# The first projection block multiplied tile by tile inside the norm phase

### Which function is being tuned?

```
h = rms_norm(x, norm_mix)              # x * rsqrt(mean(x*x) + eps) * g
z = h @ w_in                           # (1152, 2048) @ (2048, 6144): [B | C | x_in | q | k | v]
a = B * causal_dwconv3(C * x_in)
o = differential attention of q, k, v over the caches, then a norm per head
x = x + concat(a, o) @ w_out
x = x + hierarchical_moe(rms_norm(x))  # 2 of 32 experts per token
y = rms_norm(x)
```

### Which lines change?

Block 0 of the first chunk is no longer multiplied as one block of 384 columns behind tiles 3, 4 and 5. Each of its three tiles is multiplied by itself, 128 columns at a time: half of tile 0 behind the transposes of tile 1, the other half and all of tile 1 behind those of tile 2, and tile 2 behind those of tile 3. Nothing is multiplied behind tiles 4 and 5. Block 1 and block 2 stay as they were. Besides, ScalarE takes a root of the constant `eps` before it waits for the first tile of x.

```diff
+        EARLY = {1: ((0, range(0, HALF)),), 2: ((0, range(HALF, KT)), (1, range(KT))), 3: ((2, range(KT)),)}
...
                 act.wait_ge(ident_ready, 2)
+                act.activation(warm[:], c.eps[:], ACT.Sqrt)
                 one_ahead(act, root, keep_hi)
...
                     pe.wait_ge(turned, 4 * t + 4)
                     pe.sem_inc(x_done[s], 1)
+                    for tile, ks in EARLY.get(t, ()):
+                        pe.wait_ge(lo_done, 4 * (tile + 1) + 1)
+                        tile_products(pe, tile, ks, z, hT_hi, hT_lo)
                     b = t // SL - 1
-                    if b >= 0:
+                    if b >= 1:
                         pe.wait_ge(lo_done, 4 * SL * (b + 1) + 1)
                         first_products(pe, b, PIECES[t % SL], z, hT_hi, hT_lo)
...
+    def tile_products(pe, t, ks, z, x_hi, x_lo):
+
+        cols = slice(t * P, (t + 1) * P)
+        out = z[:, 0, cols]
+        for k in ks:
+            if k % HALF == 0:
+                pe.wait_ge(split[k // HALF], 2)
+            pe.matmul(out, w_hi[:, k, :], x_hi[:, k, cols], start=(k == 0), stop=False)
+            pe.matmul(out, w_hi[:, k, :], x_lo[:, k, cols], start=False, stop=False)
+            mm = pe.matmul(out, w_lo[:, k, :], x_hi[:, k, cols], start=False, stop=(k == KT - 1))
+        if k == KT - 1 and t == SL - 1:
+            mm.then_inc(z_done[0], 1)
```

More of the change, by code:

```diff
@@ L121, in phase_norm @@
         small = x[0:19, 0, 0:DC]
-        load, split_half, _, first_products, _, _, first_counts = chunks_of_weights
+        load, split_half, _, first_products, tile_products, _, _, first_counts = chunks_of_weights
         w = io.w_in.rearrange("(h k p) n -> h p k n", h=2, p=P)
         PIECES = (range(0, 5), range(5, 10), range(10, KT))
+        EARLY = {1: ((0, range(0, HALF)),), 2: ((0, range(HALF, KT)), (1, range(KT))), 3: ((2, range(KT)),)}
         tp = mem.enter_context(nc.psum_tensor("n_tp", [P, 4, 512], F32))
@@ L135, in phase_norm @@
         lw = mem.enter_context(nc.sbuf_tensor("n_lw", [P, 8], F32))
+        warm = mem.enter_context(nc.sbuf_tensor("n_warm", [P, 1], F32))
         with nc.Block() as block:
@@ L301, in first_products @@
             mm.then_inc(z_done[b], 1)
-    return load, split_half, products, first_products, z_done, z_kept, (*split, half0_used, *z_done, *z_kept)
+    def tile_products(pe, t, ks, z, x_hi, x_lo):
[9 more added lines that the diff above has]
+            mm.then_inc(z_done[0], 1)
+    return load, split_half, products, first_products, tile_products, z_done, z_kept, (*split, half0_used, *z_done, *z_kept)
 def phase_project(c, hT_hi, hT_lo, z, chunks_of_weights, first_keys, keys_loaded):
@@ L322, in phase_project @@
         tp = mem.enter_context(nc.psum_tensor("p_tp", [P, NB, 512], F32))
-        load, split_half, products, _, z_done, z_kept, _ = chunks_of_weights
+        load, split_half, products, _, _, z_done, z_kept, _ = chunks_of_weights
         zeroed, step = sem("p_zeroed"), sem("p_conv_step")
```

### What did one profiled run look like?

One profiled execution on the slowest core, in us unless ns is written; L12 is line 12 of the kernel. 1 busy time (PEld: TensorE's weight loads), 2 busy tenths in 40 slices (PEclk: granted clock), 3 DMA queues, 4 the chain that ended last, 5 costly groups with the idle time before them and its releaser, 6 DMA issues. The chain is left out here.

```text
span 3649.7 us, 51076 instructions
## 1 busy us (share of the span) xinstructions
PE 3378.6 (93%) x18429; PEld 2959.6 (81%) x18430; DVE 1667.7 (46%) x1742; ACT 1291.5 (35%) x1581; POOL 839.7 (23%) x689
## 2 busy tenths in 40 slices
PE   7999999999999887988999959999999999999990
PEld 7999999999999865656888847878888778778770
DVE  5211112100111146871021167558888858856677
ACT  4000000000000034660011037557878757746572
POOL 2223222222222211224445531101111111101010
PEclk9999999999999989998999969999999999999995
DMA  4112111212222292116344459769999969967798
GB/s 153 59 53 66 59 53 53 76 62 74 85 79 66 85 335 75 60 40 225 122 155 143 132 180 361 263 251 343 359 366 357 373 244 371 357 242 251 270 337 355
DMA packets 340683, 692.65 MB, mean 190 GB/s; under 512 B 23034, under 2 KB 150954, under 8 KB 329983
## 3 DMA queue, kind: packets, MB, share of 16 engines
q1 hardware_dynamic: 290340, 586.79, 45.3%
q10 hardware_dynamic: 37163, 66.14, 4.9%
q0 software_dynamic: 13104, 38.69, 3.0%
HBM read 638.29 MB, written 97.28 MB: 202 GB/s over the span
## 5 line engine op out<-in xcount | busy, mean ns | idle before, releaser
L1876 DVE TENSOR_TENSOR e_w_lo<-expert_raw,e_w_hi 128x2048 fp32r<-128x2048 f32 x388 | 872.5, 2287 | 254.7 <-ACT e_w_hi L1788 228.4
L1788 ACT ACTIVATE e_w_hi<-expert_raw 128x2048 fp32r<-128x2048 f32 x388 | 744.5, 1919 | 301.0 <-PE e_gu L1702 252.0
L280 PE MATMUL p_z<-hT_hi,p_w_hi 128*128 128x384 f32 x2256 | 755.0, 335 | 1.6 <-DVE p_xs L399 1.6
L282 PE MATMUL p_z<-hT_hi,p_w_lo 128*128 128x384 f32 x2256 | 753.6, 334 | 0.0
L281 PE MATMUL p_z<-hT_lo,p_w_hi 128*128 128x384 f32 x2256 | 753.6, 334 | 0.0
L280 PEld LDWEIGHTS p_z<-hT_hi,p_w_hi 128*128 128x128 f32 x2256 | 423.5, 188 | 1.9 <-DVE p_xs L399 1.9
L281 PEld LDWEIGHTS p_z<-hT_lo,p_w_hi 128*128 128x128 f32 x2256 | 423.5, 188 | 0.0
L282 PEld LDWEIGHTS p_z<-hT_hi,p_w_lo 128*128 128x128 f32 x2256 | 423.4, 188 | 0.0
L1702 PE MATMUL e_gu<-e_w_hi,e_xT_hi 128*128 128x512 f32 x1216 | 390.1, 392 | 6.3 <-issue 6.2
L1702 PE MATMUL e_gu<-e_w_lo,e_xT_hi 128*128 128x512 f32 x1216 | 387.5, 390 | 0.0
L1702 PE MATMUL e_gu<-e_w_hi,e_xT_lo 128*128 128x512 f32 x1216 | 387.4, 390 | 0.0
(11 more groups left out here) (323 smaller groups left out, 4532.3 us busy)
## 6 DMA issues: line engine op xcount, KB each, us to landing
expert_raw<-w_ei SPq DMA_DIRECT2D x256, 1024.0 KB, 8.5
expert_raw<-w_eo SPq DMA_DIRECT2D x128, 1024.0 KB, 10.4
p_w_raw<-w_in SPq DMA_DIRECT2D x96, 512.0 KB, 3.8
m_w_raw<-w_out SPq DMA_DIRECT2D x64, 512.0 KB, 4.1
d_v<-cache_v SPq DMA_DIRECT2D x8, 2048.0 KB, 8.4
rows_back<-expert_rows SPq DMA_DIRECT2D x12, 1024.0 KB, 15.7
n_x<-x SPq DMA_DIRECT2D x9, 1024.0 KB, 5.0
chunks<-p_e ACTq DMA_DIRECT2D x16, 576.0 KB, 2.8
```

What stands on the lines that cost most here:

```text
L280: pe.matmul(out, w_hi[:, k, :], x_hi[:, xk, cols], start=(k == 0), stop=False)
L282: mm = pe.matmul(out, w_lo[:, k, :], x_hi[:, xk, cols], start=False, stop=(k == KT - 1))
L1788: act.activation(w_hi[:, s, :], raw[:, r, :], ACT.Copy).then_inc(hi_done, 1)
L1876: dve.tensor_tensor(w_lo[:, s, :], raw[:, r, :], w_hi[:, s, :], ALU.subtract).then_inc(lo_done[r], 1)
```

### What were the times without the change?

| What | Before |
|---|---|
| Median time | 3646.26 us |
| Span of the profiled execution | 3649.7 us |
| TensorE busy | 3378.6 us (93%) |
| VectorE busy | 1667.7 us (46%) |
| ScalarE busy | 1291.5 us (35%) |
| GpSimd busy | 839.7 us (23%) |
| First products of the chunk, 48 of each of three kinds | 128x384, 356, 342 and 341 ns mean of one |
| Last transposes of the norm (tile 8) start | 58.25 us |

### What happened to the run time?

New time over old: 1.0021, so close to no change.

The changed kernel takes 3655.36 us, the median of 14 runs (3649.38 to 3661.25), against 3645.69 us for the kernel before in 14 runs beside them (3643.14 to 3651.1). The medians are 9.67 us apart. The ratio, which is estimated from all the runs and not from the two medians, is 1.0021, with a 95% interval of 1.0014 to 1.0029: 5 to 11 us slower, most likely 7.7 (0.0021 x 3645.69).

The account below looks back on a forecast made before the run. ScalarE and VectorE bound the norm up to tile 2, then TensorE and VectorE were close to binding. The norm's end, about 5 us later less some tenths for the early root, reaches the end nearly whole: 3650.5 us, within 3643 to 3658.

Parts of the forecast that it names:

- Where the limits lie: Norm: ScalarE and VectorE chain binds up to tile 2; from tile 3 TensorE nearly full, VectorE some 5.2 us a tile.
- The lumps: Narrow products behind tiles 1, 2, 3 take 2.8, 8.3, 5.5 us; tile 3 starts near 35.4, tile 4 near 42.8.
- The end of the norm: Tile 6 near 53.2 us instead of 48.19; the norm ends about 5 us later, less some tenths for the early root.
- The early root: Takes two 1.28 us table loads off the first tile's way; about 0.7 of 2.56 us survives at tile 1's transposes.
- The case that was held likeliest: Whole kernel: time within 0.2% of the kernel before; chance 0.67.
- the case given 0.28: Whole kernel: slower than the kernel before by over 0.2%; chance 0.28.

### Why was the prediction right, and what it left out?

**The cause.** The changed kernel is slower by a ratio of 1.0021 (1.0014 to 1.0029) because its products of the first block stand in two lumps on TensorE, where the transposes of the next tile come behind them in program order. Seventy-two products behind tile 2 take from 27.00 to 35.06 us; tile 3's transposes, whose inputs were ready at 29.68 us, wait until 35.06, where before they started at 30.51. ScalarE idled 5.97 us and VectorE 4.14 us for them. From tile 3 to tile 4 the second lump sets the pace (7.62 us, 7.56 before), from tile 4 to tile 6 VectorE does (10.14 us, 10.12 before), so the time is not won back: tile 6 starts 4.63 us late. Idle time behind the lumps then took TensorE's clock down and cost 2.24 us more, 6.87 us in all at the second chunk's first product (81.30 us against 74.43). The same narrow products laid evenly behind tiles 1 to 5, in two layouts, took the time of the kernel before (ratio 1.0001 both times, with an interval up to 1.0010, and in the one whose clock was nearly full from 20 us the second chunk at 73.68 us against 74.43), and the old wide products put into one lump behind tile 3 lost as the change did (1.0016, second chunk at 81.58 us). It is the place of the work, and not its width wherever it stands, nor the early root: without the root the change still measured 1.0016. The width has its part in how long a lump is: 72 narrow products took 8.06 us, where the old wide ones follow each other at 0.175 us for 384 columns, so that the same work in 24 of them would take about 4.2 us, an estimate from the trace before (13 steps from 40.38 to 42.66 us).

**Where the limits lie: right.** The forecast was that ScalarE and VectorE bind up to tile 2, that TensorE is nearly full from tile 3 on, and that VectorE needs some 5.2 us a tile. In the trace before, TensorE was busy 9.17 us of 30 to 40 us and 9.72 of 40 to 50; tile 3's own transposes still waited 2.67 us. In the trace after, tiles 4 to 6 are 10.14 us apart (52.82 - 42.68), 5.07 us a tile.

**The lumps: right, within 0.4 us.** At 0.115 us a product, from transposes of the same width, it put tile 3 at 35.4 us, tile 4 at 42.8 and tile 6 at 53.2. The trace has 35.06, 42.68 and 52.82; a product cost 8.06 / 72 = 0.112 us. That rate is one of the full clock, and that the clock would be full there was luck, for the forecast did not ask: the granted clock of 20 to 30 us was 0.94 here, and 0.50 in a run with 24, 24, 30, 30 and 36 narrow products behind tiles 1 to 5, where tile 2's transposes started at 27.51 us instead of 24.76. The Trainium skill's page "TensorE: Matmul & The Clock Gate" (section "Back-to-back issue gap") gives about 81 ns for a stream of products 128 columns wide; this trace does not agree, and the measurement decides. By that page's figure the first lump would be 5.8 us, an estimate.

**The end of the norm: right in direction, short by 2 us.** It said about 5 us less some tenths; the second chunk started 6.87 us later. Tile 6 gave 4.63 us of it, near the 5 of the forecast. The other 2.24 us is a term that the sum did not have: the idle time that the lumps left behind tiles 4 and 5 (2.19 and 4.08 us) took the clock of TensorE down from 2.4 to 1.2 GHz, and tile 6's transposes and the products behind them ran at half speed, 3.65 us where 1.94 had been measured. With that idle time filled with products that serve nothing, the granted clock of 50 to 60 us went from 0.66 to 1.00, and those 2.24 us came back. The Trainium skill's page "TensorE: Matmul & The Clock Gate" (section "What's actually happening") says that idle time brings the clock down to 1.2 GHz and that activity brings it back; this trace agrees, with 3.65 us against 1.94. Of the eight traces (of the two kernels and six variants), five have no idle time over 0.25 us ahead of tiles 5 and 6, and those transposes take 1.91 to 1.94 us. In the other three the clock fell there: 3.65 and 3.39 us for tile 6 after 4.08 us of idle time, and, without the early root, 3.54 us for tile 5 after 2.19 us. A hint was there before the run: the kernel before had tile 3's transposes at 3.65 us after 2.67 us of idle time, where tile 2's had taken 2.69.

**The early root: the right sign, too small to matter.** Of the two table loads of 1.28 us, 0.7 us was to survive at tile 1's transposes; it was 0.38 (18.81 to 18.43); the second tile of x landed only at 10.97 us, and its square, which waits for it, had started at 11.10 us in the kernel before. Alone it brought the second chunk 0.84 us earlier, in one execution.

**The time: 3650.5 us forecast, within 3643 to 3658; 3655.36 measured.** The case that was held likeliest, within 0.2%, was just missed: at 1.0021 the case given 0.28 came, though the interval reaches to both sides of 0.2%. The range of 15 us would have held a kernel without any loss too, so the time alone says little for the reasoning; the starts of tiles 3, 4 and 6 say more. Had the clock's 2.24 us been in the sum, it would have said about 3653; the 6.87 us of the one trace lie within the measured 5 to 11.

**How far the loss reaches the end.** In all eight traces the first transposes of the decode phase follow the second chunk's first product by 1196.1 to 1196.2 us, so the shift passes the projection whole. Behind it single executions differ by 11 us whatever the norm did (from those transposes to the end: 2379.1 us before, 2371.7 after, 2372.7 with 24, 24, 24, 36 and 36 narrow products behind tiles 1 to 5, 2367.9 for the change without the root). The repeated times carry the verdict: 1.0021 for the change, 1.0016 each for the change without the early root and for the old wide products in one lump, 1.0001 for each of the two even layouts. Whether the decode phase gives some of the shift back stays open, and so does what makes those executions differ. Their time goes with the clock granted over the whole execution: of the 14 of the changed kernel the two shortest (3649.38 and 3649.68 us) had 0.968 and 0.969, the two longest (3657.77 and 3661.25) 0.964. Why the clock differs no run shows.

### What carries over to other kernels?

When work is moved into the idle time of an engine that also feeds the critical chain, compare each piece with the idle time of that one interval, not with the sum: 24 products fitted, 72 in a row held up the chain by 4.55 us, and the same 144 laid evenly cost nothing that could be measured. Idle time that appears later on TensorE may not be free either: here gaps of 2.19 and 4.08 us took its clock down, and the next work on the chain ran at half speed. Price the transposes and products behind such a new gap at their half-clock durations too. And where a shift is a few microseconds in a kernel of 3650, read it at a milestone near the change, since the ends of two single executions differ by more.

### What did the runs show of the hardware?

TensorE's clock rises at different moments in executions of the same instructions. Up to tile 2's transposes the stream is the same in the changed kernel, in the run with its idle time filled, and in the two runs with the narrow products laid evenly behind tiles 1 to 5. With 24, 24, 30, 30 and 36 of them the granted clock stood at 0.50 for all of 20 to 30 us, while TensorE was busy 9.70 us of the 10; with 24, 24, 24, 36 and 36 it was 0.92 and in the changed kernel 0.94. Tile 2's transposes started at 27.51 us in the first of these and took 3.63 us; in the second they started at 24.83 and took 1.93, and in the run with the idle time filled, on the same chip as the first, at 25.11 and took 1.94. The second chunk came 3.95 us apart in the two even layouts (77.63 - 73.68), though they differ a little behind tile 3 as well. The Trainium skill's page "TensorE: Matmul & The Clock Gate" (section "What's actually happening") says that the chip's watch on activity does not start with the kernel, so that the rise varies, and gives half a microsecond either way; the variation here is larger, and the measurement decides.

A gap on TensorE does not always take the clock down for the work right behind it. After 2.19 us of idle time tile 5's transposes took 1.94 us in the changed kernel and in the one with the wide products in one lump, and 3.54 us in the changed kernel without the early root.

The granted clock alone does not tell the speed at the very start: the kernel before shows transposes of 3.65 us at 13.45 us, where the stretch from 10 to 20 us has 1.00 granted. Durations are the surer sign there.
